# An 8-core decoder trunk: overlapped first blocks, some transposes moved from TensorE to DMA, and a later refill of the down weights

### What is the reference?

```python
def pool_mixer(h, w_group, scale):            # even layers
    ...
        outs.append((cg - prev) / count - hf[:, :, g])      # trailing mean minus token
    pooled = jnp.stack(outs, axis=2).astype(h.dtype)
    y = jnp.einsum('blgc,gcd->blgd', pooled, w_group).reshape(Bsz, L, D_MODEL)
    return y * scale

def short_conv_mixer(h, w_in, conv_w, w_out): # odd layers
    bcv = jnp.einsum('bld,de->ble', h, w_in)
    b_gate, c_gate, v = jnp.split(bcv, 3, axis=-1)
    y = b_gate * causal_dwconv3(c_gate * v, conv_w)
    return jnp.einsum('bld,de->ble', y, w_out)

def conv_ffn(h, w_up, conv_w, w_down):
    up = jnp.einsum('bld,df->blf', h, w_up)                  # (B, L, 2*D_FF)
    gate, val = jnp.split(up, 2, axis=-1)
    gate = causal_dwconv3(gate, conv_w)
    return jnp.einsum('blf,fd->bld', jax.nn.silu(gate) * val, w_down)

def reference(...):                           # D_MODEL 1024, D_FF 2816, 2048 + 16 tokens
    ...
    for i in range(DEPTH):                    # 4 layers
        u = rms_norm(h, norm_g[i, 0])
        m = pool_mixer(u, ...) if i % 2 == 0 else short_conv_mixer(u, ...)
        h = h + rms_norm(m, norm_g[i, 1])
        u = rms_norm(h, norm_g[i, 2])
        h = h + rms_norm(conv_ffn(u, ...), norm_g[i, 3])
    return h[:, N_META:]
```

### What was edited?

It has three parts.

1. The head. `x` is loaded by SyncE ahead of most parameters, the first weight loads start with the second block, and the loop over the 9 blocks issues `mix` of block k-1 and `windows` of block k together with the norms of the blocks around them. The mixer's PSUM pair alternates between banks 4-5 and 6-7. From the seventh block on (`HEAD_UNITS`), two `up` units per step are issued.
2. The transposes. 88 of the 198 blocks of `u` are turned by `dma_start_transpose` from SyncE, with no PSUM and no copy: all 9 of the head, all but the last 4 of `P` in the other even layers, and all but the last 2 of `S` in odd layers. `P` in odd layers stays on TensorE. `uT` has 16 columns ahead of the tokens instead of 2, and `halo` has 32 partitions instead of 128.
3. The refill of the down weights. GpSimd no longer issues it during the last block of `down`, but in the first 9 units of the next phase, three pairs at unit 0 and one at each after it.

```diff
+U0 = 16
+HEAD_UNITS = 6
+def by_dma(g, l, kind, i):
+    if kind == "S":
+        return i < NB[g] - 2
+    return l % 2 == 0 and ((g, l) == (0, 0) or i < NB[g] - 4)
...
+        def mix_bank(g, l, i):
+            back = NB[g] - 1 - i
+            return 4 if back >= (4 if head(g, l) else 2) and back % 2 == 0 else 6
+
+        def wait_turned(e, g, l, kind, i):
+            turned = [(g, l, kind, q) for q in range(i + 1)]
+            dma = [T_NO[q] for q in turned if q in T_NO]
+            pe = [R_NO[q] for q in turned if q in R_NO]
+            for n in dma[-2:]:
+                e.wait_ge(d_t[n % 2], 16 * (n // 2 + 1))
+            if pe:
+                e.wait_ge(s_tv, pe[-1] + 1)
...
             def windows(g, l, i):
...
-                if m > 0:
-                    pg, pl, pi = PREV_M[m]
-                    e.wait_ge(s_xadd, X_NO[pg, pl, pi] + 1)
+                b = mix_bank(g, l, i)
+                if i >= 2:
+                    e.wait_ge(s_xadd, X_NO[g, l, i - (1 if mix_bank(g, l, i - 1) == b else 2)] + 1)
+                elif b == 4 and (g, l) != (0, 0):
+                    pg, pl = (g, l - 1) if l else (g - 1, DEPTH - 1)
+                    e.wait_ge(s_act, unit_end(pg, pl))
...
         def tensor(e):
...
-            e.wait_ge(s_init, 4)
-            e.wait_ge(s_pw, 16)
-            for p in range(4 * NB[0]):
-                chain_e(p, range(NB[0]), (0, 0))
+            started = 0
+            for k in range(NB[0] + 2):
+                if k == 1:
+                    e.wait_ge(s_pw, 8)
+                if 0 <= k - 1 < NB[0]:
+                    mix(0, 0, k - 1)
+                if k < NB[0]:
+                    windows(0, 0, k)
+                if k >= HEAD_UNITS:
+                    for t, j in UP_ORDER[started:started + 2]:
+                        up(0, 0, t, j)
+                    started += 2
...
         def scalar(e):
...
+            m_square(0, 0, 0)
+            m_hi(0, 0, 0)
+            started, late = 0, None
+            for k in range(NB[0] + 2):
+                if 0 <= k - 1 < NB[0]:
+                    w_evac(0, 0, k - 1)
+                if k < NB[0]:
+                    send_halo(0, 0, k)
+                if k + 1 < NB[0]:
+                    m_square(0, 0, k + 1)
+                if 0 <= k - 1 < NB[0]:
+                    x_square(0, 0, k - 1)
+                if k + 1 < NB[0]:
+                    m_hi(0, 0, k + 1)
+                if 0 <= k - 2 < NB[0]:
+                    p_square(0, 0, k - 2)
...
         def gpsimd(e):
...
+            def refill_down(g, l, n):
+                if (g, l) != (0, 0):
+                    pg, pl = (g, l - 1) if l else (g - 1, DEPTH - 1)
+                    refill(pg, pl, "dn", min(5 + 2 * n, JC - 1))
...
                         for n in range(len(IN_ORDER)):
                             chain_s(4 * NB[g] + n, g, l)
+                            if n < 9:
+                                refill_down(g, l, n)
...
-                        part = p - 4 * (len(blocks) - 1)
-                        if part > 0:
-                            refill(g, l, "dn", (0, 6, 11, 17)[part] - 1)
-                    refill(g, l, "dn", JC - 1)
...
         def sync(e):
+            def turn(g, l, kind):
+                k = FILL[g, l, kind]
+                if k >= 1:
+                    e.wait_ge(s_keep, k)
+                if (g, l) != (0, 0):
+                    pg, pl = (g, l - 1) if l else (g - 1, DEPTH - 1)
+                    e.wait_ge(s_val, unit_end(pg, pl))
+                for i in range(NB[g]):
+                    if (g, l, kind, i) not in T_NO:
+                        continue
+                    n = T_NO[g, l, kind, i]
+                    tok, nt = block_tok(g, i)
+                    e.wait_ge(s_u, U_NO[g, l, kind, i] + 1)
+                    e.dma_start_transpose(out=uT[:, :, U0 + tok:U0 + tok + nt],
+                                          in_=u[0:nt, U_NO[g, l, kind, i] % 2, :]).then_inc(d_t[n % 2], 16)
```

More of the change, by code:

```diff
@@ L84, in block_of @@
     return next(i for i in range(NB[g]) if tok < sum(block_tok(g, i)))
+def by_dma(g, l, kind, i):
+    if kind == "S":
+        return i < NB[g] - 2
+    return l % 2 == 0 and ((g, l) == (0, 0) or i < NB[g] - 4)
 def numbers():
-    no = {k: {} for k in "FXPMST"}
+    no = {k: {} for k in "FXPMSTRU"}
     for g in range(NG):
@@ L110, in numbers @@
             fill[g, l, "P"] = len(fill)
-    return no["F"], no["X"], no["P"], no["M"], no["S"], no["T"], unit, short, fill
-F_NO, X_NO, P_NO, M_NO, S_NO, T_NO, UNIT, SHORT, FILL = numbers()
+    return [no[k] for k in "FXPMSUTR"] + [unit, short, fill]
+F_NO, X_NO, P_NO, M_NO, S_NO, U_NO, T_NO, R_NO, UNIT, SHORT, FILL = numbers()
+U_KEY = list(U_NO)
 def unit_end(g, l):
@@ L190, in build @@
         PM = [win[:, q * 128:(q + 1) * 128] for q in range(4)]
-        PH = [win[:, 512 + q * 16:512 + (q + 1) * 16] for q in range(4)]
+        PH = [win[0:32, 512 + q * 16:512 + (q + 1) * 16] for q in range(4)]
         PMETA = [[win[0:NMETA, 576 + (2 * q + k) * 16:576 + (2 * q + k + 1) * 16] for k in range(2)] for q in range(4)]
         ident = win[:, 704:832]
-        d_par, d_win, d_pw = sem("d_par"), sem("d_win"), sem("d_pw")
+        d_par, d_win = sem("d_par"), sem("d_win")
+        d_pw = [sem(f"d_pw{i}") for i in range(2)]
         d_w = [sem(f"d_w{i}") for i in range(R)]
@@ L210, in build @@
         s_u, s_t, s_tv = sem("s_u"), sem("s_t"), sem("s_tv")
+        d_t = [sem(f"d_t{i}") for i in range(2)]
         s_fill, s_keep, s_mkeep = sem("s_fill"), sem("s_keep"), sem("s_mkeep")
@@ L250, in stores_before, with head @@
             return sum(1 for q in range(idx % HSLOT, idx + 1, HSLOT) if q > 0)
-        def positions(chain, nb):
-            return 4 * nb
+        def head(g, l):
+            return (g, l) == (0, 0)
+        def mix_bank(g, l, i):
[9 more added lines that the diff above has]
+                e.wait_ge(s_tv, pe[-1] + 1)
         def tensor(e):
@@ L317, in chain_e @@
                 i -= shift
[L318 to L324, removed]
+                if r == 0 and NB[g] - 4 <= i - 4 < NB[g] - 1:
+                    if i - 3 >= NB[g] - 2:
                         e.wait_ge(s_xadd, X_NO[g, l, i - 3] + 1)
-                        transposes(g, l, "P", i - 4, 7)
+                    transposes(g, l, "P", i - 4, 7)
                 if r == 0 and 0 <= i - 2 < NB[g]:
@@ L335, in chain_s @@
                 i, r = divmod(p, 4)
-                if r == 0 and 0 <= i - 2 < NB[g]:
-                    if i - 2 < 2:
-                        e.wait_ge(s_xadd, X_NO[g, l - 1, NB[g] - 1] + 1)
+                if r == 0 and NB[g] - 2 <= i - 2 < NB[g]:
                     transposes(g, l, "S", i - 2, 6 + i % 2)
@@ L357, in up @@
                     elif first == 1:
-                        e.wait_ge(s_tv, T_NO[g, l, "P", NB[g] - 5] + 1)
+                        e.wait_ge(s_xadd, X_NO[g, l, NB[g] - (5 if head(g, l) else 3)] + 1)
                     elif (g, l) != (0, 0):
@@ L462, in tensor @@
                     else:
-                        prev = range(NB[0]) if (g, l) == (0, 0) else down_blocks(g, l - 1) if l else down_blocks(g - 1, DEPTH - 1)
                         for n, (t, j) in enumerate(UP_ORDER):
-                            chain_e(4 * len(prev) + n, prev, (g, l))
+                            if not head(g, l):
+                                prev = down_blocks(g, l - 1) if l else down_blocks(g - 1, DEPTH - 1)
+                                chain_e(4 * len(prev) + n, prev, (g, l))
+                            elif n < started:
+                                continue
                             up(g, l, t, j)
@@ L494, in evac_t @@
                     e.wait_ge(s_keep, k)
-                e.activation(out=uT[:, :, HC + tok:HC + tok + nt],
+                e.activation(out=uT[:, :, U0 + tok:U0 + tok + nt],
                              in_=ps16[:, b * 1024:(b + 1) * 1024].rearrange("p (c t) -> p c t", c=KC)[:, :, 0:nt],
@@ L578, in x_square @@
                 e.wait_ge(s_x, n + 1)
-                square("X", n, bank(out_pair(g, i) if l % 2 else 6, 2)[0:nt, :], nt)
+                square("X", n, bank(out_pair(g, i) if l % 2 else mix_bank(g, l, i), 2)[0:nt, :], nt)
             def p_square(g, l, i):
@@ L594, in fetch_x @@
                     if idx == HSLOT:
-                        e.wait_ge(s_u, T_NO[0, DEPTH - 1, "P", 0] + 1)
+                        e.wait_ge(s_u, U_NO[0, DEPTH - 1, "P", 0] + 1)
                     else:
                         e.wait_ge(d_s[idx % HSLOT], 16 * stores_before(idx - HSLOT))
[L598 to L604, removed]
+                e.dma_start(out=hslot(g, i), in_=x_d[g // 2, (g % 2) * 1024 + i * 128:(g % 2) * 1024 + (i + 1) * 128, :]
+                            ).then_inc(d_x[idx % HSLOT], 16)
             def store(g, i):
@@ L629, in chain_e @@
                 if r == 0:
-                    if 0 <= i - 4 < NB[g] - 1:
```

(104 more changed lines are left out.)

63 lines of the change are left out of this document (33 added, 30 removed).

### What does the profiler show before the change?

One profiled execution on the slowest core, in us unless ns is written; L12 is line 12 of the kernel. 1 busy time (PEld: TensorE's weight loads), 2 busy tenths in 40 slices (PEclk: granted clock), 3 DMA queues, 4 the chain that ended last, 5 costly groups with the idle time before them and its releaser, 6 DMA issues.

```text
span 5073.5 us, 95677 instructions; the slowest of 8 cores (5066.6 to 5073.5 us)
## 1 busy us (share of the span) xinstructions
PE 4877.6 (96%) x32020; PEld 2971.9 (59%) x32020; DVE 3050.1 (60%) x4746; ACT 2089.9 (41%) x3947; POOL 792.2 (16%) x1769
## 2 busy tenths in 40 slices
PE   2999999999999999999999999999999999999999
PEld 2655656556565565656656566565665656565564
DVE  3646656457564665746656466664756557565573
ACT  3433444334443444434354343533435334453342
POOL 1012111111111212111020110201112111111110
PEclk8999999999999999999999999999999999999999
DMA  6426426254462552635455454444456445252542
GB/s 136 70 38 99 84 38 115 42 100 76 98 127 43 100 94 39 114 58 97 72 132 94 74 88 78 78 82 75 76 98 128 67 83 89 49 106 52 100 67 63
DMA packets 119390, 421.21 MB, mean 83 GB/s; under 512 B 14768, under 2 KB 17072, under 8 KB 118912
## 3 DMA queue, kind: packets, MB, share of 16 engines
q0 software_dynamic: 94608, 344.19, 40.8%
q10 hardware_dynamic: 13632, 38.22, 2.3%
q1 hardware_dynamic: 10672, 32.68, 2.0%
HBM read 738.20 MB, written 17.17 MB: 149 GB/s over the span
## 4 chain that ended last, share of the span: by engine, by line
PE 88%; DVE 4%; issue 3%; POOL 2%; ACT 1%; SPq 0%; DMA 0%; ACTq 0%; DVEq 0%; POOLq 0%
PE ps L375 23%; PE ps L369 23%; PE ps L438 22%; PE ps L400 13%; PE ps L419 4%; PE ps L267 1%; PE ps L306 1%; DVE ps L767 1%; POOL rs L925 1%; ACT junk L485 1%; POOL ring L1010 1%; PE ps L292 1%; DVE ps L755 1%; PE ps L293 1%; DVE h L758 0%
## 5 line engine op out<-in xcount | busy, mean ns | idle before, releaser
L375 PE MATMUL ps<-uT,ring 128*128 128x342 bf16 (+3 forms) x8448 | 1406.0, 309 | 18.4 <-DVE act L826 18.4
L369 PE MATMUL ps<-uT,ring 128*128 128x344 bf16 (+3 forms) x8448 | 1413.4, 310 | 0.3 <-issue 0.2
L438 PE MATMUL ps<-ring,act 128*128 128x512 bf16 (+1 forms) x5764 | 1272.5, 380 | 7.7 <-DVE act L826 7.7
L680 ACT ACTIVATE ab<-ps,par 128x341 f32<-128x341 f32 (+3 forms) x1056 | 577.2, 547 | 1371.4 <-PE ps L369 1367.5
L375 PEld LDWEIGHTS ps<-uT,ring 128*128 128x128 bf16 x8448 | 820.1, 97 | 437.3 <-issue 23.6
L369 PEld LDWEIGHTS ps<-uT,ring 128*128 128x128 bf16 x8448 | 818.0, 97 | 412.7 <-issue 1.9
L835 DVE SCALAR_TENSOR_TENSOR ab<-ps,par,ab 128x341 f32<-128x341 f32 (+3 forms) x1056 | 607.0, 575 | 657.9 <-ACT ab L680 657.0
L438 PEld LDWEIGHTS ps<-ring,act 128*128 128x128 bf16 (+1 forms) x5764 | 557.7, 98 | 659.8 <-issue 15.0
L1010 POOL DMA_DIRECT2D ring<-weights x656 | 351.5, 540 | 2558.1 <-PE ps L375 1977.5
L400 PE MATMUL ps<-uT,ring 128*128 128x343 bf16 (+5 forms) x4608 | 678.8, 309 | 7.2 <-DVE h L758 7.2
L838 DVE SCALAR_TENSOR_TENSOR ab<-ps,par,ab 128x341 f32<-128x341 f32 (+3 forms) x1056 | 607.5, 575 | 112.9 <-DVE ab L835 3.7
(11 more groups left out here) (52 smaller groups left out, 2490.5 us busy)
## 6 DMA issues: line engine op xcount, KB each, us to landing
ring<-weights POOLq DMA_DIRECT2D x656, 512.0 KB, 9.4
h<-x ACTq DMA_DIRECT2D x32, 512.0 KB, 4.5
out<-h ACTq DMA_DIRECT2D x32, 512.0 KB, 2.7
gX<-gains SPq DMA_DIRECT2D x16, 512.0 KB, 6.5
gP<-gains SPq DMA_DIRECT2D x16, 512.0 KB, 8.5
gF<-gains SPq DMA_DIRECT2D x16, 512.0 KB, 10.9
gS<-gains SPq DMA_DIRECT2D x8, 512.0 KB, 6.0
act<-pool_w SPq DMA_DIRECT2D x8, 256.0 KB, 20.8
```

The source lines that it names most:

```text
L369: x = e.matmul(bank(gb)[:, 0:nn + HC], lhsT=wg[:, k * 128:(k + 1) * 128], rhs=uT[:, k, o:o + nn + HC], start=(k == 0), stop=(k == KC - 1))
L375: x = e.matmul(bank(vb)[:, 0:nn], lhsT=wv[:, k * 128:(k + 1) * 128], rhs=uT[:, k, o + HC:o + HC + nn], start=(k == 0), stop=(k == KC - 1))
L438: x = e.matmul(bank(b + hf)[0:nt, :], lhsT=act[:, j, tok:tok + nt], rhs=w[:, hf * 512:(hf + 1) * 512], start=(j == 0), stop=(j == JC - 1))
L680: e.activation(out=ab[:, n % 3, 0:nn], in_=bank(UP_BANK[n % 3][0])[:, 2:nn + 2], func=AF.Copy, scale=fc_ap(l, 2, j)).then_inc(s_t2, 1)
```

### How long did it take before?

| | |
|---|---|
| time, median of 3 runs | 5075.93 us |
| profiled execution: time, span | 5074.99 us, 5073.5 us |
| spans of the 8 cores | 5066.6 to 5073.5 us |
| TensorE matmul busy | 4877.6 us (96%), granted clock 0.993 to 0.999 |
| VectorE busy | 3050.1 us (60%) |
| ScalarE busy | 2089.9 us (41%) |
| GpSimd busy | 792.2 us (16%) |
| GpSimd's DMA queue (the weights) | 344.19 MB, 40.8% of 16 engines' span |
| chain that ended last | TensorE 88%, VectorE 4%, no visible wait 3%, GpSimd 2%, ScalarE 1% |
| the 1584 transposes (L267) | 121.3 us busy, each 220 ns from start to end, overlapping |

### What was predicted before the run?

TensorE was taken to set the time, busy for 96% of the span and 88% of the chain that ended last. 5076 - 55 - 35 - 5 + 20 = 5001; predicted 5000 us, range 4952 to 5042.

### Faster or slower?

Slower: a run takes 1.9% more time than it did.

The change makes the kernel slower: 5166.4 to 5175.4 us in three executions, where the kernel before takes 5074.8 to 5075.9 us, a ratio of 1.0189 with a 95% interval of 1.0166 to 1.0212.

A forecast was written before the change was run, and what follows sets the result against it.

The forecast's parts named there:

- the sum: Whole kernel: 5076 - 55 - 35 - 5 + 20 = 5001 us, from head, transposes, waits for `u` and refill.
- The strongest way named to the other side: DMA transposes outlast a block, holding up post-norms and TensorE in 15 phases by 8 us or more: 5110 us; slower by over 2%: 0.05.
- The transposes: Outside the head, 79 blocks moved from TensorE to DMA, eight transposes taking 0.44 us: 35 us saved.
- The waits for `u`: Ahead of transposes, TensorE waited 22.6 us for `u`; a few of these waits go, some 5 us saved.
- The head: Start of the kernel: overlapped blocks end the ten up units near 102 us instead of 158.8, some 55 us saved.
- 7 us per overlapped step: In the head: first mix near 17 us instead of 46.8, seventh step starting near 52 us.
- 10 us per step: In the head: five steps with two up units each bring ten units to about 102 us.
- The refill: Odd phases after down: later weight loads land late, about 2.5 us in each of 8 phases, 20 us added.

### Why was the prediction wrong?

**The main cause was no term of the sum.** The change also shrinks the tile `halo` from 128 partitions to 32. The prediction added up the head, the transposes and the refill, and put this edit at nothing without a reason. With it, TensorE goes from 128-row matmuls to one of 32 rows and back 8 times in each of 64 blocks, and each such pair of changes costs 0.19 us: three matmuls that took 0.14 us take 0.32 us. With the halo tile alone put back on 128 partitions, the changed kernel takes 5081 to 5085 us instead of 5166 to 5175. With it alone put on 32 partitions, the kernel before goes from 5076 to 5187 us. And with half as many changes of row count and as many 32-row matmuls, two groups of three take 0.46 us, about halfway between 0.65 and 0.27. That is 89 to 111 us of loss. The 512 pairs make 97 of it, and TensorE was busy in that time, so nothing hid it. Some 10 to 14 us more, on core 6, go with stretches at half clock (1.2 GHz) behind the changed matmuls: in the up phases after the first, 48 us on core 6 with the tile on 32 partitions and 14 us with it back on 128. What makes the clock fall there was not tested.

The strongest way named to the other side, DMA transposes that outlast a block, did not happen: they land in 3.1 us in the median, and one, in the head, took 21.5. (Its price was added up wrongly as well: 15 phases of 8 us on top of 5001 make 5121 us, not 5110.)

**The transposes: the numbers fit.** The prediction priced 79 blocks outside the head at 0.44 us each, 35 us. The down phases of even layers, with 50 of them, fell from 654.7 to 632.4 us on core 6, and those of odd layers, with 29, from 675.0 to 662.4 us once the halo tile was back: 22.3 + 12.6 = 34.9 us. No run put these transposes alone back on TensorE, so the match is of sizes only.

**The waits for `u`: wrong, and small.** Some 5 us of TensorE's 22.6 us of waits for `u` ahead of transposes should have gone; 22.4 us are left, all ahead of transposes that stayed on TensorE.

**The head: the direction was right on some cores, the size was a quarter.** 55 us were forecast. With the halo tile back, the first down phase starts at 279.9 us on core 6 instead of 294.0: 14 us. On the four cores whose clock dropped in that run it starts at 297 to 298 us, so the slowest core gained nothing there. On core 6 three steps failed.

First, 7 us per overlapped step was assumed, from a first mix at 17 us. With the halo tile back, that mix stood at 20.8 us, the steps took some 9 us, and the seventh began at 64.8 us instead of 52 (its first matmuls on TensorE):

```profile
64.80 1.86 PE L342 MATMUL ps<-pwres,pooled 128*128 128x256 bf16 x8 [6.19 <-ACT pooled L576]
```

Second, 10 us per step was assumed for the five steps with up units; they took 61 us, and the ten units ended at 126 us instead of 102. In the kernel after two post-norms stand 17.4 us apart there (its rows on VectorE and TensorE):

```profile
106.56 1.29 DVE L823 SCALAR_TENSOR_TENSOR ps<-ps,rs,gX 128x1024 f32<-128x1024 f32 x1 [3.24 <-POOL rs L1006]
109.33 0.27 PE L327 MATMUL ps<-win,hi 128*128 128x128 bf16 x1 [5.26 <-DVE h L826]
123.96 1.29 DVE L823 SCALAR_TENSOR_TENSOR ps<-ps,rs,gX 128x1024 f32<-128x1024 f32 x1 [3.24 <-POOL rs L1006]
```

The last four blocks of the head share one PSUM pair, because the up units need the other; so the windows of a block wait until the post-norm of the block ahead has read it (5.26 us here), and the overlap is lost where it was counted on. These three waits are 17.9 us, with the halo tile on 32 partitions and on 128. TensorE also ran at half clock for parts of these steps, before and after: behind such a wait, and the windows that follow it, 8 matmuls took 2.5 us instead of 1.35. No run gave the last blocks two pairs.

Third, all units of the third tile need the last block, and its DMA transpose was issued at 133.28, 1.6 us after the first of five weight loads (timeline of GpSimd and of TensorE, then the chain that ended last):

```profile
131.64 2.74 POOL L1091 DMA_DIRECT2D ring<-weights  x5
...
155.27 2.48 PE L398 MATMUL ps<-uT,ring 128*128 128x348 bf16 x8 [15.61 <-DMA uT<-u]
```

```profile
133.28 21.50 DMA uT<-u
```

It took 21.5 us to land, and TensorE stood for 15.6. With the five loads issued behind it, on top of the halo tile on 128 partitions and the old refill, the first down phase starts 11 to 15 us earlier on the four cores whose clock did not drop to 0.81.

**The refill: the right mechanism, too small.** 20 us were forecast over 8 short phases, from loads issued after the last block's root and needed 7 us into the phase. With the old refill put back on top of the halo tile, the kernel takes 5051 us instead of 5083: 32 us. The term was sized with one core's share of bandwidth, as if all cores were alike. The short phases grew by 34 to 40 us on cores 0, 3, 5 and 6 (690.9 to 725.2 on core 6) and by 11 to 13 us on cores 1, 2, 4 and 7, and the slowest core sets the time. With the halo tile back the four slow ones were 0, 2, 5 and 6. Why the cores fall into these two groups was not tested.

**The sum.** On core 6, with the halo tile back, 14 + 35 - 32 (the short phases) comes to 17 us of gain, and 16.0 were measured (5073.5 to 5057.5). On the slowest core the rest of the change is worth nothing as it stands (5075 to 5083 us), because the refill and a clock of 0.81 in the head of some cores take it back. With the old refill it is about 24 us (5075.4 to 5051.3), a gain whose ratio, 0.997 (0.992 to 1.002), is not clear of none.

### What carries over to other kernels?

Do not cut the rows of a small matmul that stands between full ones: zero rows cost TensorE nothing that the timelines here show, while a change of row count and back costs 0.19 us here, more than the three matmuls of a group together. Read the shapes of every matmul that a diff touches in the profile, not only the parts its description names. A refill that is put off to the next phase must still land before the ring runs dry on the slowest core, and a small transfer on the critical path must be issued ahead of the large ones that can wait.

### What was not expected of the hardware?

- A change between 128-row and 32-row matmuls costs TensorE 0.10 us one way and 0.08 us back, with no idle time and no wait shown: it appears only as busy time of the matmuls around it (121.2 us for 512 `hi` matmuls, 82.2 without it).
- With these changes in the stream, the granted clock fell to 0.5 behind them more often, for 3.4 or 6.8 us at a time, in the kernel before as in the one after.
- In all three runs that have the new head and the halo tile on 128 partitions, the granted clock stood at 0.81 of full speed for 139 to 153 us in and after the head, on some cores only, broken only by stretches at 0.5, and much of it with TensorE fully busy: groups of 8 matmuls of 349 columns began 1.43 us apart instead of 1.19. All six executions of 5081 to 5085 us with the halo tile alone put back have two to four cores at a mean clock of 0.983 to 0.987, and the others at 0.989 or more. In the profiled run with the halo tile alone put back it was cores 0 to 3, whose first down phase starts at 297 to 298 us instead of 278 to 280; with the old refill as well it was cores 0 and 1; with the weight loads issued behind the last transpose besides, cores 0, 1, 6 and 7. The profiled runs of before and after have none of it. Two more have it far from the head: the kernel before with the halo tile on 32 partitions, on cores 4 and 5 for 308 and 301 us in all, from 1378 and from 2651 us on, and the run with half the changes of row count, on cores 0 and 1 for 162 and 159 us from 2667 us on. The Trainium skill, page TensorE: Matmul & The Clock Gate, section Seeing it yourself, tells of a limit at 13/16 that takes a whole die once three of its cores run dense matmuls, and holds while the load lasts. The level agrees; the extent does not, as two cores of each die were spared in the run with the weight loads behind the transpose, and it ended under full load. What sets it off was not tested.
